# Merge stages of a two-part transformer kernel: the high and low copies of a merged row issued one and two output tiles later

## The diff under test

The high copy of a row becomes a step of its own. In the first block it is issued after the next row's `mix`, and the low half in the middle of the row after that. In the second block the high copy is issued after the next row's `mix2`, and the low half after the next row's `mix3`. The last rows are finished behind the loop. The number of instructions on each engine stays the same.

```diff
@@ -412,10 +412,14 @@
                     done.add(i)
                     o.step("sig", l, i)
             o.run(o.linear("PA", l, j))
-            if j:
-                o.step("mixlo", l, j - 1)
+            if j > 1:
+                o.step("mixlo", l, j - 2)
             o.run(o.linear("PB", l, j))
             o.step("mix", l, j)
+            if j:
+                o.step("mixhi", l, j - 1)
+        o.step("mixlo", l, KT - 2)
+        o.step("mixhi", l, KT - 1)
         o.step("mixlo", l, KT - 1)
         for j in range(KT):
             def evac(j):
@@ -621,8 +625,13 @@
                 o.run(o.linear("BR", l, 3 * j + g))
                 if g == 1:
                     o.step("mix2", l, j)
+                    if j:
+                        o.step("mix3hi", l, j - 1)
             o.step("mix3", l, j)
-            o.step("mix3lo", l, j)
+            if j:
+                o.step("mix3lo", l, j - 1)
+        o.step("mix3hi", l, KT - 1)
+        o.step("mix3lo", l, KT - 1)
         after = ("nw", 1) if l == 0 else ("fw", 0)
         for j in range(KT):
             if j > 1:
@@ -1555,9 +1564,9 @@
                     act.wait_ge(*drained["G", l, i])
                     do(G[l][:, i, :], G[l][:, i, :], ACTF.Sigmoid).then_inc(S["sig"], 1)
 
-                elif kind == "mix":
+                elif kind == "mixhi":
                     l, j = key
-                    act.wait_ge("mixed", no[step])
+                    act.wait_ge("mixed", no["mix", l, j])
                     do(M[l][0][:, j, :], G[l][:, j, :], ACTF.Copy).then_inc(S["mix_hi"], 1)
 
                 elif kind == "lin" and key[0] == "FU" and key[3] == KT - 1:
@@ -1686,9 +1695,9 @@
                     act.wait_ge(*drained["MG", l, 16 + j])
                     do(t, t, ACTF.Sigmoid).then_inc(S["gate3"], 1)
 
-                elif kind == "mix3":
+                elif kind == "mix3hi":
                     l, j = key
-                    act.wait_ge("mixed3", no[step])
+                    act.wait_ge("mixed3", no["mix3", l, j])
                     act.wait_ge("tile", work.sweep_of["MG", l, 23])
                     do(hh2[:, j, :], MG[l][:, j, :], ACTF.Copy).then_inc(S["mix3_hi"], 1)
 
@@ -2068,7 +2077,7 @@
                 elif kind == "mixlo":
                     l, j = key
                     dve.wait_ge("mixed", no["mix", l, j])
-                    dve.wait_ge("mix_hi", no["mix", l, j])
+                    dve.wait_ge("mix_hi", no["mixhi", l, j])
                     tt(M[l][1][:, j, :], G[l][:, j, :], M[l][0][:, j, :].bitcast(F32), ALU.subtract).then_inc(S["mix"], 1)
 
                 elif kind == "block2":
@@ -2273,7 +2282,7 @@
                 elif kind == "mix3lo":
                     l, j = key
                     dve.wait_ge("mixed3", no["mix3", l, j])
-                    dve.wait_ge("mix3_hi", no["mix3", l, j])
+                    dve.wait_ge("mix3_hi", no["mix3hi", l, j])
                     tt(hl2[:, j, :], MG[l][:, j, :], hh2[:, j, :].bitcast(F32), ALU.subtract).then_inc(S["mix3"], 1)
 
         tensor_program()
```

## The program it belongs to

```python
def merge_branches(ya, yb, ga, gb, w_pa, w_pb, w_o):            # first block
    m = jax.nn.sigmoid(ga) * (ya @ w_pa) + jax.nn.sigmoid(gb) * (yb @ w_pb)
    return m @ w_o

def hybrid_layer(...):                                          # second block
    ...
    branches = jnp.stack([y_a * jax.nn.silu(dsa_z), y_b * jax.nn.silu(sb_z),
                          y_c * jax.nn.silu(ml_z)], axis=2)
    proj = jnp.einsum('bsgc,gcd->bsgd', branches, w_branch)
    gates = jax.nn.sigmoid(merge.reshape(bsz, seq, N_BRANCHES, D_MODEL).astype(jnp.float32))
    mixed = jnp.sum(gates * proj, axis=2)
    return x + (mixed @ w_out).astype(x.dtype)
```

## Where the time went without the edit

| what | value |
|---|---|
| median of 3 runs | 1987.15 us (1985.73 to 1997.27) |
| profiled execution: its span from first to last instruction, the one time given for it | 1992.4 us |
| mean granted TensorE clock in it | 0.985 |
| PE busy | 1899.1 us, 95% of the span |
| PE weight loads busy | 1595.1 us, 80% |
| DVE busy | 1074.4 us, 54% |
| ACT busy | 871.3 us, 44% |
| POOL busy | 332.7 us, 17% |

### Profiler output for the unedited kernel

The page is one execution under the profiler, slowest core; times in us unless marked ns, Lnnn a source line. Parts: engine busy times, 40 slices in busy tenths (PEclk is TensorE's granted clock), DMA queues, the critical chain, the costliest instruction groups (busy, mean ns, idle before and its releaser), DMA issues. The chain is left out here.

```text
span 1992.4 us, 30807 instructions
## 1 busy us (share of the span) xinstructions
PE 1899.1 (95%) x12540; PEld 1595.1 (80%) x12540; DVE 1074.4 (54%) x2040; ACT 871.3 (44%) x1518; POOL 332.7 (17%) x158
## 2 busy tenths in 40 slices
PE   6999999999999999998999999998999999899997
PEld 3765576786888888695798999987889989788896
DVE  4335655534111111436876655778756787875676
ACT  3313444523221322333564544547564554655553
POOL 0231222343443444230000000110001001000100
PEclk9999999899999999998999999999999999999999
DMA  8333421236222332534136655553434455333441
GB/s 344 127 126 106 141 83 64 70 100 222 95 95 95 106 96 91 196 136 159 65 117 212 201 184 187 170 189 108 143 115 135 138 171 178 117 127 128 127 136 66
DMA packets 76732, 272.28 MB, mean 137 GB/s; under 512 B 8240, under 2 KB 11568, under 8 KB 76592
## 3 DMA queue, kind: packets, MB, share of 16 engines
q1 hardware_dynamic: 74656, 266.37, 39.6%
q10 hardware_dynamic: 1936, 3.94, 0.6%
HBM read 269.23 MB, written 1.05 MB: 136 GB/s over the span
## 5 line engine op out<-in xcount | busy, mean ns | idle before, releaser
L971 PE MATMUL bank<-h,high 128*128 128x256 f32 (+1 forms) x2208 | 721.4, 327 | 17.4 <-DVE h L2277 3.8
L973 PE MATMUL bank<-h,low 128*128 128x256 f32 (+1 forms) x2208 | 691.2, 313 | 0.0
L972 PE MATMUL bank<-h,high 128*128 128x256 f32 (+1 forms) x2208 | 690.7, 313 | 0.0
L1380 ACT ACTIVATE high<-raw 128x1024 fp32r<-128x1024 f32 x408 | 425.9, 1052 | 213.3 <-PE bank L973 208.7
L971 PEld LDWEIGHTS bank<-h,high 128*128 128x128 f32 x2208 | 418.3, 189 | 95.9 <-issue 50.4
L1780 DVE TENSOR_TENSOR low<-raw,high 128x1024 fp32r<-128x1024 f32 x287 | 357.2, 1249 | 180.5 <-ACT high L1380 178.9
L972 PEld LDWEIGHTS bank<-h,high 128*128 128x128 f32 x2208 | 419.7, 190 | 25.7 <-issue 1.7
L973 PEld LDWEIGHTS bank<-h,low 128*128 128x128 f32 x2208 | 418.1, 189 | 26.2
L1714 POOL TENSOR_TENSOR low<-raw,high 128x1024 fp32r<-128x1024 f32 x121 | 293.7, 2432 | 560.0 <-ACT high L1380 560.0
L1723 POOL TENSOR_TENSOR few<-few,halves 128x2 f32<-128x2 f32 (+2 forms) x27 | 27.0, 998 | 749.0 <-DVE few L1882 749.0
L1824 DVE TENSOR_TENSOR gt<-bank,gt 128x512 f32<-128x512 f32 (+1 forms) x44 | 24.5, 558 | 194.3 <-PE bank L973 194.3
(11 more groups left out here) (300 smaller groups left out, 2808.2 us busy)
## 6 DMA issues: line engine op xcount, KB each, us to landing
raw<-stream SPq DMA_DIRECT2D x504, 512.0 KB, 3.4
xc<-x_in SPq DMA_DIRECT2D x1, 1024.0 KB, 5.5
xc<-ctx_in SPq DMA_DIRECT2D x1, 1024.0 KB, 7.7
cst<-consts ACTq DMA_DIRECT2D x1, 896.0 KB, 6.3
cst<-consts ACTq DMA_DIRECT2D x1, 704.0 KB, 4.1
ukw<-uk ACTq DMA_DIRECT2D x1, 512.0 KB, 5.4
uvw<-uv ACTq DMA_DIRECT2D x1, 512.0 KB, 6.3
out<-xc ACTq DMA_DIRECT2D x1, 512.0 KB, 2.9
```

The costliest lines, as they stand in the source:

```text
L971: mm(dst, wh, xh, start=start, stop=False)
L972: mm(dst, wh, xl, start=False, stop=False)
L973: return mm(dst, wl, xh, start=False, stop=stop)
L1380: do(high[:, i % PAIRS, :], raw[:, slot % SLOTS, :], ACTF.Copy).then_inc(S["hi"], 1)
```

## Forecast, written ahead of the run

TensorE was taken to bound the kernel, nearly so in the merge stages. Some 5 us of second-block drain waits and 1 us in first-block layer 1 made about 6 of 1987.15 us: 1981 us predicted, range 1975 to 1989.

## On the chip

The edit saved 1.2% of the run time.

The changed kernel took 1965.62 us (median of 4 runs, 1963.44 to 1974.04) against 1989.2 us for the kernel before, run beside it: a ratio of 0.9882, 95% interval 0.9854 to 0.991, faster by 1.2%. That is about 23.5 us, where 6 were forecast, and outside the range that was given.

A forecast was written before the change was run, and what follows sets the result against it.

The forecast's parts named there:

- Where gains can come from: Merge stages: only TensorE's idle time can be won; first-block layer 0, with no gap in 40.30 us, gives nothing.
- The mechanism: Second block: drains are late because VectorE stands before low halves, and ScalarE 16.3 us before high copies whose sum isn't ready.
- The size of the drain waits: Second block: TensorE's drain waits are 3.2 us in layer 0, 4.4 in layer 1; some 5 of 7.6 us go.
- The wait at a stage's end stays: Second-block layer 1: the 1.9 us wait stays about as it is, the last row's chain being as long as before.
- First-block layer 1, put at 1 us: First-block layer 1: TensorE has 3.65 us of gaps in 28, of which 1 us is won.
- The strongest way to the other side: Stage ends: put-off halves hold up first output tiles some 1.5 us in each of four stages; kernel takes 1992 us.

## Review

### Why the prediction was wrong

The prediction said: TensorE's idle time in the merge stages is all that can be won; it comes from late drains; some two thirds of 7.6 us of drain waits in the second block go, 1 us in the first, and the wait at a stage's end stays: 6 us. The kernel became faster by 1.2%, about 23.5 us.

**The main cause of the outcome** is a ring between ScalarE and VectorE in the second block's merge stages: weight low half, drains, sum, ScalarE's high copy of that sum, gate sigmoid, next weight high half, weight low half. ScalarE takes its steps in the order of the list, so a copy whose sum isn't ready keeps back the next weight slot. Two rows (output tiles) took 10.6 us round the ring and 8.5 us on TensorE. With the copy a tile later the sum no longer releases the next weight half, and the rows run at TensorE's 8.5 us. Changing the second block alone gave a ratio of 0.9922. Moving the second block's high copy, with its low half right behind it, gave the whole of that (0.9913); moving the low half alone gave none (1.0009); and leaving both copies where they were but taking the 0.83 us sigmoid out of the ring, into the time in which ScalarE stood anyway, gave a ratio of 0.9945. In the profiled pair, whose spans are 30.2 us apart, the second block's stages make up 17.4 us, first-block layer 1's stage 6.7, and a feed-forward stretch whose steps are the same in both kernels another 6.7; that the change brought this last part isn't shown.

**Where gains can come from: right for the stages.** First-block layer 0, whose TensorE had no gap, gave nothing; its stage took the same time, and the output product behind it 0.5 us more.

**The mechanism: half right.** ScalarE standing before a copy that isn't ready was named, and it is the cause. VectorE standing before the low half was named beside it, and it is not: without that stand (4.4 us cut to 0.2) the time was the same, because VectorE then stood 10.0 us instead of 5.0 before the next weight half. The stand was slack: VectorE would have waited a moment later anyway. What the prediction left out is that the steps close into a ring slower than TensorE: it took each late drain as a delay of its own.

**The size of the drain waits failed.** 7.6 us was read for both second-block layers, and two thirds of it were to go. By the weight-load rows of the whole stage TensorE waited 6.3 us for drains and 2.1 us at the end in either layer, 16.8 us for the two. Between the same matmuls the two stages took 45.4 and 42.7 us before and 36.8 and 33.9 us after, 17.4 us less: all of it went. Three things made the term small. The window of layer 0 ended at 1602 us, and two of its eight waits for drains, 1.3 us by the rows read, came behind that. The rows read were those of the matmuls, whose recorded ends overlap the next start: a matmul lasts 0.28 us in the record and the next starts 0.118 us after it, so each gap looks some 0.16 us shorter than it is. And two thirds was put for a share that was the whole. The weight-load rows had the right size from the start: in layer 0 8.4 us, against 8.6 measured. By the Trainium skill's page "Perfetto Trace Analysis", section "Tensor Engine Instruction (MATMUL, LD_WEIGHTS)", the profiler estimates a TensorE instruction's end rather than observing it, and by its section "Identifying the Most-Contended Engine" matmul busy time is not a good measure of how close a kernel is to its roofline, and the busy share of the weight loads is among what to use instead. In this stage matmul busy time, 38.93 of 45.40 us, leaves 6.5 us idle, and the weight loads', 36.94 us, leaves 8.5.

**"The wait at a stage's end stays": wrong.** The 2 us inside the second block's output products, before the block that reads the last row, went to nothing. The wait was put down to the last row's own chain, but that chain came late because VectorE had fallen behind over the rows. In the changed kernel's layer 0 TensorE reaches that block 4.9 us after the output product's first matmul. The last row's low half started 7.6 us after that matmul before and 3.5 us after it with the change. With the second block's high copies moved and each low half right behind its copy, which leaves the last row's steps in their old order, it started after 3.8 us and the wait was gone too; with only the sigmoid moved it started after 6.9 us, and 1.9 us of the wait stayed.

**First-block layer 1, put at 1 us, gave 6.7 us**; with the first block alone changed the kernel's ratio was 0.997 (0.9954 to 0.9986). TensorE waited there 1.9 us for drains and 2.0 us at the end, by the matmuls' rows, and behind these gaps the granted clock was 0.50 from 1058.2 to 1061.6 us, the 1.2 GHz level. In three profiles with this block as before and no such fall the same matmuls took 34.4 us, with it 35.8 and 36.8, and with the block changed 29.0. So 5.4 us are the gaps, and the rest goes with the lower clock in the executions where it fell. Which of the two moved halves opens this stage wasn't tried.

**The strongest way to the other side**, that the halves put off to a stage's end hold up the output product by 1.5 us in each of four stages, came about in first-block layer 0 alone, as a wait of 0.7 us by the weight-load rows, 0.5 us in the starts of the matmuls, early in its output product.

### What to carry to other kernels

When TensorE has gaps at a steady beat, follow the chain over two or three tiles: if it returns to its start without touching a matmul, compare its length with TensorE's time for the same tiles; the difference, times the tiles, is a first estimate of the prize. Here that is 2.1 us for two rows, 8.4 us for the eight of a layer. Measured were 8.6 and 8.8 us: 5.5 in the rows, where the ring sets the beat only from the fourth on, and the rest as two waits in the output product behind them (0.9 and 2.1 us in layer 0). An engine that takes its steps in order and makes the next tile's operand should not stand before the last tile's result; issue that copy a tile later, or put other work that must be done into the stand. Take gaps from the starts of matmuls or from the weight loads, over the whole stage.

### What was not expected of the hardware

At a granted clock of 1.00 and with no gap, runs of three matmuls of 128x256 per block went at 113.3 or at 117.8 ns from start to start, and kept the one or the other for 1,500 matmuls (170.0 or 176.7 us). By the Trainium skill's page "TensorE: Matmul & The Clock Gate", section "Back-to-back issue gap", an isolated matmul of 256 columns has a gap of 262 cycles, 109 ns at 2.4 GHz by my estimate; neither spacing here is that, and the measurement decides. Both profiles of the changed kernel have 170.0 us, and those of the kernel before and of the five variants have 176.7. In the second block's output products it is the other way about: 136 matmuls of layer 0 behind the wait took 15.5 us in the kernel before, 113 ns each, and 16.1 us in both profiles of the changed kernel, which has no wait there, 118 ns each; layer 1 is alike, so 0.6 us of each layer's gain went back. The wait alone doesn't settle it: with only the sigmoid moved it stayed in both layers, and the matmuls behind it went at 113 ns in layer 0 and at 118 in layer 1. What sets the one or the other wasn't found.
